# Seven of sixteen up units computed by seven block products for eight

## The diff under test

The up units 3, 5, 7, 9, 11, 13 and 15 are computed as a 2 x 2 by 2 x 2 block product in seven block products (Winograd's form of Strassen's method). The weights of such a unit are cut in four blocks (two groups of output rows by two halves of the 1024 inner rows), the tokens in four (two halves of the inner rows by two of the tokens). VectorE makes four sums of weight blocks for each unit (S1 to S4) and, once, four of token blocks (T1 to T4, in up unit 1); all seven weight pieces and the four token sums are split into high and low parts. The products gather in three of the idle banks; ScalarE copies four of them out, VectorE adds, ScalarE does relu, square and the rounding, GpSimd the low part. The pieces of a unit are made at seven points of the unit before it, and the next load into its raw slot follows the seventh. The modulated tokens stay in `xhat1` instead of passing through `tmp`, and some buffers have other places.

```diff
+SEVEN = [u for u, x in enumerate(UNITS) if x[0] == "up" and x[1] >= 3 and x[1] % 2]
+PRODUCTS = [("11", "11", 0, True), ("12", "21", 1, True), ("S2", "T2", 0, False), ("S1", "T1", 2, True),
+            ("S3", "T3", 0, False), ("S4", "22", 2, False), ("22", "T4", 0, False)]
+PIECES = ["11", "12", "S1", "S3", "S2", "22", "S4"]
+WX = ["S3", "S2", "S4"]
+TX = ["T2", "T1", "T3", "T4"]
...
+    if x.u in SEVEN:
+        return 0 if x.n else len(PRODUCTS)
...
+CUTS = [len(PIECES) if u in SEVEN else 4 for u in SPLITS]
...
+            at_ = x.n * parts(x) + c
+            if squared is not None and at_ == 0:
+                yield ("low", squared, 0)
+            elif squared is not None and at_ == 2:
+                yield ("low", squared, 1)
+                squared = None
...
+            if x.kind == "up" and x.i == 1 and at_ == 0:
+                yield ("combine",)
+            if x.kind == "up" and x.i == 1 and 2 <= at_ < 6:
+                yield ("halve", at_ - 2)
+            if x.u in SEVEN:
+                yield ("seven", x, c)
+            if squared is not None and at_ == 0:
+                yield ("relu", squared)
+            elif squared is not None and at_ == 1:
+                yield ("squared", squared)
...
-            if at < 4 and (x.kind, x.i) != ("up", 0) and x.split + 1 < len(SPLITS):
+            if (x.kind, x.i) != ("up", 0) and x.split + 1 < len(SPLITS) and at < CUTS[x.split + 1]:
...
-                if at == 3 and SPLITS[x.split + 1] in AFTER:
+                if at == CUTS[x.split + 1] - 1 and SPLITS[x.split + 1] in AFTER:
                     yield ("load", AFTER[SPLITS[x.split + 1]])
...
+            def product(x, c):
...
+                pe.wait_ge(s_lo, cuts(x.split, PIECES.index(wa) + 1))
...
+                else:
+                    pe.wait_ge(s_kept, 4 * j + {2: 1, 4: 2, 5: 3, 6: 4}[c])
+                for k in range(4):
...
+                    for n, (l, r) in enumerate(((0, 0), (0, 1), (1, 0))):
+                        mm = pe.matmul(bank[:, 0:HALF], w[l], t[r], start=(start and k == 0 and n == 0), stop=(k == 3 and n == 2), skip_group_check=True)
...
+            def halve(c):
+
+                act.wait_ge(s_tx, c + 1)
+                done(act.activation(tR[:, c, 0, :], tF[:, c, 1, :], ACT.Copy), s_thi)
+
+            def seven(x, c):
...
+                if c == 5:
+                    act.wait_ge(s_added, 3 * j + 3)
+                    done(act.activation(kept(x, 0)[:], kept(x, 0)[:], ACT.Relu))
+                    squares_of(x, 0)
+                    return
...
+                act.wait_ge(s_prod, 6 * j + c + 1)
...
+                done(act.activation(halves_of(x, dst[0])[dst[1]], bank[:, 0:HALF], ACT.Copy), s_kept)
...
+            def squares_of(x, n):
...
+                done(act.activation(t, t, ACT.Square))
+                done(act.activation(actR[:, i // 4 % 2 * 4 + i % 4, 0, :], t, ACT.Copy), s_rhi)
...
+            def combine():
+
+                dve.wait_ge(s_hhi, 2 * KT)
+                done(dve.tensor_tensor(combined("T1"), tokens_of("12"), tokens_of("11"), ALU.subtract))
+                done(dve.tensor_tensor(combined("T2"), tokens_of("22"), combined("T1"), ALU.subtract))
+                done(dve.tensor_tensor(combined("T4"), tokens_of("21"), combined("T2"), ALU.subtract), s_tx, 2)
+                done(dve.tensor_tensor(combined("T3"), tokens_of("22"), tokens_of("12"), ALU.subtract), s_tx, 2)
+
+            def halve(c):
+
+                dve.wait_ge(s_thi, c + 1)
+                done(dve.tensor_tensor(tR[:, c, 1, :], tF[:, c, 1, :], tR[:, c, 0, :].bitcast(F32), ALU.subtract), s_tlo)
+
+            def sums(n, q):
...
+                if q == 0:
+                    dve.wait_ge(s_raw[SLOT[u]], raw_loads(u))
+                    done(dve.tensor_tensor(one, cut(w, "21"), cut(w, "22"), ALU.add), s_sum)
+                    done(dve.tensor_tensor(three, cut(w, "11"), cut(w, "21"), ALU.subtract), s_sum)
+                elif q == 3:
+                    done(dve.tensor_tensor(one, one, cut(w, "11"), ALU.subtract), s_sum)
+                elif q == 5:
+                    done(dve.tensor_tensor(one, cut(w, "12"), one, ALU.subtract), s_sum)
+
+            def seven(x, c):
...
+                done(dve.tensor_tensor(to, to, add, ALU.add), s_added)
...
+            def low(x, n):
...
+                done(pool.tensor_tensor(a_[:, 1, :], kept(x, n)[:], a_[:, 0, :].bitcast(F32), ALU.subtract), s_rlo)
```

More of the change, by code:

```diff
@@ L153, in tiles @@
             out.append(Tile(len(out), u, kind, i, n, split, 6 + i % 2))
+        elif u in SEVEN:
+            out.append(Tile(len(out), u, kind, i, n, split, 8 + n))
         else:
@@ L167, with cuts @@
 ADDED = [(x.half, k) for x, k in zip(FINAL, FINAL_K) if 0 < k <= SUMMED]
+def cuts(n, q=0):
+    return sum(CUTS[:n]) + q
+PLAIN = [x.t for x in TILES if x.kind == "up" and x.u not in SEVEN]
 TANH = [x.t for x in TILES if x.kind in ("rq", "ga", "gr", "rg")]
@@ L176, in count_read @@
         return TANH.index(t) + 1
-    return sum(READER[x.kind] == reader for x in TILES[:t + 1])
+    return sum(READER[x.kind] == reader and x.u not in SEVEN for x in TILES[:t + 1])
 PREP = 4
@@ L352, in walk @@
                 scanning = None if c else scanning
+        if x.u in SEVEN:
+            if x.n:
+                squared = x
+            continue
         if turning:
@@ L407, in program @@
         ones = sb("ones", [P, P])
-        levels = sb("levels", [P, MASK], U8)
         own_seq = sb("own_seq", [SMP, NB // 2])
@@ L436, in stage @@
             st, out = ExitStack(), []
-            for name, shape in tensors:
-                out.append(sb(name, shape, F32, st))
+            for name, shape, *dt in tensors:
+                out.append(sb(name, shape, *(dt or [F32]), st))
             st.close()
@@ L465, in program @@
         QE, KE, ATT, G = [qe0, qe1], [ke0, ke1], [att0, att1], [g0, g1]
[L466 to L469, removed]
+        (_, levels) = stage(("gap4", [P, 24600]), ("levels", [P, MASK], U8))
+        (actR, tR, xhat1) = stage(("actR", [P, KT, 2, TOK], F32R), ("tR", [P, 4, 2, 4 * HALF], F32R), ("xhat1", [P, KT, TOK]))
+        (_, _, *wX, kept0, kept1) = stage(("gap5", [P, KT * 2 * TOK]), ("gap6", [P, 4 * 2 * 4 * HALF]),
+                                          *[(f"wx_{b}", [P, 2, 4 * P], F32R) for b in WX], ("kept0", [P, TOK]), ("kept1", [P, TOK]))
+        (_, tF) = stage(("gap7", [P, KT * 2 * TOK]), ("tF", [P, 4, 2, 4 * HALF]))
+        (_, *late) = stage(("gap3", [P, KT * 2 * TOK]), *[(f"late{i}", [P, UW]) for i in range(len(LATE))])
         xhat = [xhat0, xhat1]
@@ L516, in program @@
         s_sq2, s_ahi, s_alo = sem("s_sq2"), sem("s_ahi"), sem("s_alo")
+        s_tx, s_thi, s_tlo = sem("s_tx"), sem("s_thi"), sem("s_tlo")
+        s_sum, s_prod, s_kept, s_freed, s_added, s_rhi, s_rlo = (sem(n) for n in ("s_sum", "s_prod", "s_kept", "s_freed", "s_added", "s_rhi", "s_rlo"))
         s_xw, s_yt, s_yc = sem("s_xw"), sem("s_yt"), sem("s_yc")
@@ L572, in decay, with cut, columns, summed @@
             return G[r % 2][:, DECAY[m]:DECAY[m] + w // m].rearrange("p (a two) -> p a two", two=2)
+        def cut(t, b):
+            k, m = 4 * (int(b[1]) - 1), P * (int(b[0]) - 1)
+            return t.rearrange("p (k c) -> p k c", c=UC)[:, k:k + 4, m:m + P]
+        def columns(t):
+            return t[:, 0:4 * P].rearrange("p (k c) -> p k c", c=P)
+        def summed(b):
+            return tmp[2 if b == "S3" else 3]
+        def piece(n, b):
+            u = SPLITS[n]
+            w = wR[split_index(n)]
+            if b in WX:
+                dst = [columns(wX[WX.index(b)][:, part, :]) for part in range(2)]
+            else:
+                dst = [cut(w[:, part, :], "21" if b == "S1" else b) for part in range(2)]
+            return (columns(summed(b)) if b[0] == "S" else cut(raw[SLOT[u]][:], b)), dst
+        def bank_of(x, i):
+            return A[(3, 1, 2)[i]]
+        def tokens_of(b):
+            k, h = 4 * (int(b[0]) - 1), int(b[1]) - 1
+            return xhat1[:, k:k + 4, h * HALF:(h + 1) * HALF]
+        def combined(b):
+            return tF[:, TX.index(b), 1, :].rearrange("p (k c) -> p k c", c=HALF)
+        def kept(x, n):
+            return (kept0, kept1)[n]
+        def halves_of(x, n):
+            return kept(x, n)[:, 0:HALF], kept(x, n)[:, HALF:TOK]
         def act_tile(x):
@@ L602, in load @@
                 if u in BEFORE:
-                    sp.wait_ge(s_lo, 4 * (SPLITS.index(BEFORE[u]) + 1))
+                    sp.wait_ge(s_lo, cuts(SPLITS.index(BEFORE[u]) + 1))
                 s = s_raw[SLOT[u]]
@@ L770, in stats @@
                 mm.then_inc(s_stat, 1)
+            def product(x, c):
+                j = SEVEN.index(x.u)
+                wa, tb, i, start = PRODUCTS[c]
+                bank = bank_of(x, i)
+                pe.wait_ge(s_lo, cuts(x.split, PIECES.index(wa) + 1))
+                if j == 0 and c == 0:
+                    pe.wait_ge(s_dve_free, count_read(LAST[LATE[-1]], "dve"))
```

(165 more changed lines are left out.)

## What the kernel has to compute

```python
h2 = rms_norm(x, norm_mlp) * (1.0 + sc_m) + sh_m               # 576 x 1024
x = x + g_m * (jnp.square(jax.nn.relu(h2 @ w_up)) @ w_down)    # w_up 1024 x 4096, w_down 4096 x 1024
```

## Baseline

| what | value |
|---|---|
| median of three runs | 1150.77 us (1150.51 to 1152.46) |
| the profiled execution: time, span | 1152.23 us, 1150.4 us |
| TensorE busy (matmul) | 1099.8 us, 96% of the span |
| VectorE, ScalarE, GpSimd busy | 682.5, 487.3, 88.1 us |
| granted TensorE clock, mean of the span | 0.987 |
| chain that ended last | PE 79%, DVE 11%, ACT 5%, issue 3% |

### Profiler output for the unedited kernel

The page is one execution under the profiler, slowest core; times in us unless marked ns, Lnnn a source line. Parts: engine busy times, 40 slices in busy tenths (PEclk is TensorE's granted clock), DMA queues, the critical chain, the costliest instruction groups (busy, mean ns, idle before and its releaser), DMA issues.

```text
span 1150.4 us, 21500 instructions
## 1 busy us (share of the span) xinstructions
PE 1099.8 (96%) x8725; PEld 1041.6 (91%) x8725; DVE 682.5 (59%) x1512; ACT 487.3 (42%) x851; POOL 88.1 (8%) x65
## 2 busy tenths in 40 slices
PE   5899999998999999999999998899999999999997
PEld 4698889976999999999899998899999999999997
DVE  5736554444487877778875545637355563636465
ACT  3543556456544454643444224542323323242334
POOL 2400000000000000000000011420101001010101
PEclk9899999999999999999999999999999999999998
DMA  9884333212321313222222481222232223223202
GB/s 307 270 296 155 116 106 109 77 38 74 119 93 56 113 58 113 77 76 69 81 83 88 152 255 42 65 83 74 74 110 74 74 75 109 74 74 97 73 16 83
DMA packets 108775, 120.20 MB, mean 104 GB/s; under 512 B 2692, under 2 KB 98780, under 8 KB 108389
## 3 DMA queue, kind: packets, MB, share of 16 engines
q1 hardware_dynamic: 108677, 118.83, 32.2%
HBM read 108.99 MB, written 11.80 MB: 105 GB/s over the span
## 4 chain that ended last, share of the span: by engine, by line
PE 79%; DVE 11%; ACT 5%; issue 3%; DMA 1%; POOL 0%; SPq 0%; DVEq 0%; ACTq 0%; POOLq 0%
PE PS L847 59%; PE PS L802 4%; PE PS L956 2%; DVE wR L1403 2%; PE PS L820 2%; ACT wR L1086 1%; PE PS L793 1%; DVE xhat L1371 1%; PE PS L926 1%; PE PS L904 1%; PE PS L890 1%; ACT pr L1213 1%; DMA xn<-in_x_sample 1%; PE PS L769 1%; PE PS L996 1%
## 5 line engine op out<-in xcount | busy, mean ns | idle before, releaser
L847 PE MATMUL PS<-hR,wR 128*128 128x288 f32 x3744 | 523.5, 298 | 0.8 <-issue 0.8
L847 PEld LDWEIGHTS PS<-hR,wR 128*128 128x128 f32 x3744 | 502.7, 188 | 9.7 <-issue 8.8
L1403 DVE TENSOR_TENSOR wR<-raw,wR 128x512 fp32r<-128x512 f32 x260 | 203.1, 781 | 107.7 <-ACT wR L1086 100.2
L847 PE MATMUL PS<-actR,wR 128*128 128x288 f32 (+2 forms) x1920 | 260.9, 297 | 1.8 <-DVE actR L1545 1.8
L847 PEld LDWEIGHTS PS<-actR,wR 128*128 128x128 f32 x1920 | 257.0, 189 | 3.0 <-DVE actR L1545 2.0
L1086 ACT ACTIVATE wR<-raw 128x512 fp32r<-128x512 f32 x260 | 164.4, 632 | 140.6 <-PE PS L847 132.9
L1465 DVE CAST actR<-tmp 128x576 fp32r<-128x576 f32 x32 | 15.2, 476 | 125.8 <-ACT tmp L1197 125.8
L802 PE MATMUL PS<-wR,hR 128*128 128x256 f32 x600 | 77.5, 286 | 0.0
L802 PEld LDWEIGHTS PS<-wR,hR 128*128 128x128 f32 x600 | 73.4, 191 | 1.8 <-issue 1.7
L1420 DVE SCALAR_TENSOR_TENSOR xT<-PS,mods,xT 128x288 f32<-128x288 f32 x68 | 35.2, 518 | 62.8 <-PE PS L847 56.2
L1196 ACT ACTIVATE tmp<-PS 128x576 f32<-128x576 f32 x32 | 20.9, 652 | 120.0 <-PE PS L847 117.7
(11 more groups left out here) (219 smaller groups left out, 1066.1 us busy)
## 6 DMA issues: line engine op xcount, KB each, us to landing
raw<-in_w_in SPq DMA_DIRECT2D x30, 1024.0 KB, 5.2
raw<-in_w_up SPq DMA_DIRECT2D x16, 1024.0 KB, 5.4
raw<-in_w_down SPq DMA_DIRECT2D x16, 1024.0 KB, 5.1
mid<-in_w_ada SPq DMA_DIRECT2D x12, 1024.0 KB, 5.2
ada<-in_w_ada SPq DMA_DIRECT2D x8, 1024.0 KB, 12.0
S<-in_state_hgrn SPq DMA_DIRECT2D x8, 512.0 KB, 4.4
out_hgrn_sample<-S SPq DMA_DIRECT2D x8, 512.0 KB, 6.7
raw<-in_w_out SPq DMA_DIRECT2D x4, 1024.0 KB, 5.6
```

The source lines that it names most:

```text
L847: mm = pe.matmul(PS[:, 2 * x.pair + h, 0:size], weights(x, w, k, col), rhs[r], start=(k == 0 and n == 0), stop=(k == last and n == 2))
L1403: done(dve.tensor_tensor(w[:, 1, cols], raw[SLOT[SPLITS[n]]][:, cols], w[:, 0, cols].bitcast(F32), ALU.subtract), s_lo)
```

## A guess before measuring

TensorE alone was taken to set the time where the change acts. 1150.8 - 11.2 (fewer matmuls) + 3.5 (wait ahead of up unit 2) + 0.5 (bank copies) = 1143.6 us, range 1139.5 to 1149.0.

## On the chip

About level: a run takes 0.23% more time than it did.

| | before | after |
|---|---|---|
| median of 20 runs | 1150.64 us | 1152.95 us |
| ratio to before, 95% interval | | 1.0023 (1.0013 to 1.0033) |
| profiled execution: time, span | 1152.23, 1150.4 us | 1153.06, 1151.3 us |
| VectorE, ScalarE busy | 682.5, 487.3 us | 732.2, 527.9 us |
| first matmul of up 1 to first turn of the output | 736.90 to 1116.57: 379.67 us | 735.02 to 1117.42: 382.40 us |

The change made the kernel slightly slower, by 0.23%, about 2.6 us. The last row of the table is the stretch that the change touches, taken from the start times on TensorE; it is 2.73 us longer, about as the runs are.

A forecast was written before the change was run, and what follows sets the result against it.

The forecast's parts named there:

- 84 matmuls less, 11.2 us: In the seven changed up units, 84 matmuls each instead of 96; 84 fewer in all at 0.133 us, 11.2 us off.
- A one-time wait of 3.5 us for the token sums: Ahead of up unit 2, TensorE stands some 3.5 us, once, because VectorE combines and splits tokens in up 1.
- The step that said VectorE's order in up 1 makes the wait: In up 1, low parts of unit 2's weights come after the token combinations, at about 753 instead of 744.0 us.
- Copies out of the three banks hide behind one product, 0.5 us in all: Inside a seven-product unit, each copy takes ScalarE about half a microsecond, within one product of 1.6 us; 0.5 us added altogether.
- The way to a slower time that the forecast named: In seven-product units, bank hand-overs not hiding: 28 waits of 0.45 us, 12.6 us, giving 1155.7 us; slower had chance 0.09.
- that the rest of the new work has room: In each plain unit ahead of a seven-product one, VectorE has room for about 5 us more work in 12.7 us.

## Looking back

### Why the prediction was wrong

The forecast was 1143.6 us, faster than the 1150.64 us of the kernel before; the changed kernel measured 1152.95 us, 0.23% slower.

- **84 matmuls less, 11.2 us: right.** With the first down tile taken out earlier and the token sums left out, the stretch from up 1 to the output is 12.2 us shorter than before (367.45 for 379.67). A whole seven-product unit takes 11.16 us from start to start, which is 84 x 0.133. The other 1.0 us is not the products': it lies in the pairs of down units, 25.45 us each for 25.57 to 25.63 before, since the kernel before already lost 0.1 to 0.2 us in each pair to the wait named below.
- **A one-time wait of 3.5 us for the token sums: right in size, and in part in its cause.** Leaving the sums out took 4.0 us off the stretch (371.43 to 367.45): 3.0 us ahead of up 2, as forecast, and most of the rest inside up 3, which the forecast did not have. The step that said VectorE's order in up 1 makes the wait was not the whole of it: with the sums moved behind the next weights' low parts, TensorE waited 3.6 us in up 3 instead, at a lower clock besides.
- **Copies out of the three banks hide behind one product, 0.5 us in all: they hide.** TensorE waited for one once, 0.6 us, and that wait is gone with the token sums left out, so it belongs to these and the copies by themselves cost nothing. The way to a slower time that the forecast named, 0.45 us at each of 28 such hand-overs, did not come.
- **The failing step: that the rest of the new work has room.** The forecast set VectorE's new work against the length of the plain unit and looked for hand-overs only in the new banks. Of ScalarE's new work it counted the copies alone, and the old bank pairs of the two down units that follow have no term in its sum, though the first tile there was taken out with no time to spare even before the change (in the pair read, the banks came free at 832.54 us and were wanted at about 832.5). In the changed kernel ScalarE has there 5.8 us of relu, square, rounding and high parts without a gap (774.75 to 780.57 us). VectorE's low part of the second quarter of the next weights waits for that and then for GpSimd (1.36 us for 0.69), and the first down tile is taken out only behind it. TensorE's third tile needs that bank pair. With this wait the two down units take 27.02 us, without it 25.45: 1.57 us in each of seven rounds, 11.0 us, and this is the main cause of the outcome: with that tile taken out ahead of the second low part, and nothing else altered, the kernel took 1140.2 us, 0.992 of before.

So the 2.73 us by which the stretch grew are -12.2 without waits and token sums, +4.0 for the token sums and +11.0 for the waits. These are differences of the same four stretches and add up by construction; what bears them out are the separate readings, 84 matmuls at 0.133 us and seven times 1.57 us.

How much of each wait belongs to whom: with GpSimd's low part moved away it was 0.64 us of 1.31, so the overlap with GpSimd makes about half. With ScalarE's second square moved instead it was 0.21, and with VectorE's take-out moved it was gone. A change in any one of the three queues relieved it, wholly or in part.

The Trainium skill, PSUM — Partial Sum Buffer, "Engine vs sequencer instructions", says that the queues of ScalarE, VectorE and GpSimd are strictly first in, first out. The trace agrees: VectorE was idle for 1.41 us ahead of the low part at 780.66, though the matmuls of the tile that it takes out next had been finished since about 778.8 (they are the first half of the 6.5 us from 775.55).

### What to carry to other kernels

When work moves from TensorE to engines with idle time, don't sum busy times: follow, through each engine's list, what stands ahead of the instruction that gives a bank back, in the next unit too, and how much time to spare that instruction has now; a row without idle time does not show that there is any to spare. A take-out that frees a bank belongs ahead of preparation that isn't due yet; moving one take-out ahead of one such piece turned 0.23% slower into 0.8% faster. Where an engine had too much to do for two units in a row, moving the work within them only moved the wait.

### What the runs showed of the hardware

A wait of about 3 us on TensorE can cost more than itself, and not in every run: behind the same 2.8 us wait, up 2 took 12.80 us in two traces (granted clock 1.00) and 14.33 us in two others (0.76 over 7 us, so a mix of the two levels, 1.2 and 2.4 GHz). These four kernels differ only behind up 3, so a traced difference of this kind is no effect of an edit; up to the first down matmul, 0.7 of the 1.5 us were left.
